# Routed experts: the scatter's loop order is exchanged, and a block's token rows come by indirect DMA from a DRAM scratch

### What is the reference?

```python
logits = xt @ wr + br
probs = softmax(logits)
topv, topi = top_k(probs, 2)
topv = topv / topv.sum(-1)
comb = sum(one_hot(topi, 8) * topv)          # tokens x experts
for e in range(8):                            # 1024 -> 1408 -> 1024
    out = out + comb[:, e:e+1] * ((silu(xt @ wg[e]) * (xt @ wu[e])) @ wd[e])
```

### What was edited?

The scatter's two loops change places: for each group g the four row groups j follow each other, the four banks are all closed in the last round, and the wait for `acc_done`, which had the same value for every j, stands once ahead of them. The gather by one-hot matmuls goes, with `sm` and `tab`. ACT writes `hn_tok` so that the 256 columns of each strip j lie together; SP stores it to a DRAM scratch of 1280 rows of 1 KB (token times 4 plus j). DVE computes for each of up to 42 groups and 128 partitions which scratch row belongs there (`source`), by one more small set of matmuls on PE. For each block, DVE copies that block's three columns of `source` to `now`, POOL issues three indirect DMAs (128 rows of 1 KB each) into `picked`, and DVE transposes `picked` into `xg`.

```diff
 # SP, ahead of its loop over blocks
+            for t, m in enumerate(TT):
+                e.wait_ge(hn_part, 2 * t + 2)
+                e.dma_start(rows_d[t * 4 * P:(t * P + m) * 4, :].rearrange("(p j) d -> p (j d)", j=4), hn_tok[0:m, t, :]
+                            ).then_inc(rows_out, 16)
             e.wait_ge(routed, 1)
...
 # POOL
+            def pick(n):
+                e.wait_ge(now_ready, n + 1)
+                e.sem_inc(now_seen, 1)
+                for g in range(NG):
+                    e.indirect_dma_start(out=picked[:, g, :], out_offset=None, in_=rows_d[:, :],
+                                         in_offset=bass.IndirectOffsetOnAxis(ap=now[:, g:g + 1], axis=0)
+                                         ).then_inc(picked_landed, 16)
+            e.wait_ge(rows_out, 48)
+            pick(0)
+            e.wait_ge(routed, 1)
+            last = e.value_load(nbi[0:1, 1:2], min_val=NE - 1, max_val=NBLK - 1)
+            with e.Fori(0, last) as b:
+                pick(b + 1)
...
 # PE
-            def gather(n):
...
+            e.wait_ge(r_dve, 3)
+            for n in range(2):
+                for t, m in enumerate(TT):
+                    hit = R_HIT + (3 * n + t) * P
+                    inn = R_IN + (3 * n + t) * NBLK * NG
+                    mm = e.matmul(ps[0][:, 0:NBLK * NG], route[0:m, hit:hit + P], route[0:m, inn:inn + NBLK * NG],
+                                  start=n + t == 0, stop=n + t == 3)
+            mm.then_inc(r_pe, 1)
             e.wait_ge(routed, 1)
             last = e.value_load(nbi[0:1, 1:2], min_val=NE - 1, max_val=NBLK - 1)
             e.wait_ge(hn_part, 6)
-            gather(0)
-            e.wait_ge(r_dve, 3)
+            e.wait_ge(r_dve, 4)
...
             def scatter(n, h):
-                for j in range(4):
-                    i = 2 * j + h
-                    e.wait_ge(acc_done, n * 8 + 4 * (h + 2))
-                    for g in range(NG):
+                e.wait_ge(acc_done, n * 8 + 4 * (h + 2))
+                for g in range(NG):
+                    for j in range(4):
                         mm = e.matmul(ps[4 + j][:, 0:T], y[32 * j:32 * j + 32, g, h * P:(h + 1) * P],
                                       wt[32 * j:32 * j + 32, g, :], start=g == 0, stop=g == NG - 1)
-                    mm.then_inc(sc_done, 1)
+                        if g == NG - 1:
+                            mm.then_inc(sc_done, 1)
...
-                if more:
-                    e.wait_ge(acc_done, b * 8 + 16)
-                    gather(b + 1)
 # DVE, routing (set-up of iota32, segs and lane, ten short operations before the logits, is left out)
-            for n in range(2):
-                ins = e.tensor_tensor(tab[:, n, :, :], ...)
-            link(ins)
-            link(e.tensor_scalar(tab[:]..., -1.0, None, ALU.add))
-            pick(0, 3)
+            NS = NBLK * NG
+            link(e.tensor_tensor(d6, R(R_V, 6).unsqueeze(2).broadcast_to([P, 6, NS]), segs..., ALU.subtract))
+            link(e.tensor_scalar(R(R_IN, 6 * NS), R(R_D, 6 * NS), 0.0, None, ALU.is_ge))
+            link(e.scalar_tensor_tensor(out=R(R_IN, 6 * NS), in0=R(R_D, 6 * NS), scalar=float(GS),
+                                        in1=R(R_IN, 6 * NS), op0=ALU.is_lt, op1=ALU.mult))
+            link(e.tensor_tensor(R(R_X, 6 * NS), R(R_IN, 6 * NS), R(R_D, 6 * NS), ALU.mult))
+            link(e.tensor_reduce(R(R_A, 6), R(R_X, 6 * NS)..., AX.X, ALU.add))
+            for q in range(6):
+                ins = e.tensor_scalar(R(R_HIT + q * P, P), iota32[:], R(R_A + q, 1), lane[:, q % 3:q % 3 + 1],
+                                      ALU.is_equal, ALU.mult)
+            ins.then_inc(r_dve, 1)
+            e.wait_ge(r_pe, 4)
+            link(e.tensor_scalar(source[:], ps[0][:, 0:NS], lane[:, 4:5], None, ALU.add))
+            e.tensor_copy(now[:], source[:, 0:NG]).then_inc(now_ready, 1)
...
 # DVE, blocks
             def tokens(n):
+                e.wait_ge(picked_landed, n * 48 + 48)
                 for g in range(NG):
-                    e.wait_ge(g_done, n * 3 + (g + 1))
-                    e.transpose(xg[:, g, :, :]..., ps[4 + g][:, 0:DW]).then_inc(xs_ready, 1)
+                    e.transpose(xg[:, g, :, :]..., picked[:, g, :]).then_inc(xs_ready, 1)
+            def follow(n):
+                e.wait_ge(xs_ready, n * 3)
+                e.tensor_copy(now[:], source[:, bass.ds(n * 3, 3)]).then_inc(now_ready, 1)
...
             def expert(b, more):
+                if more:
+                    follow(b + 1)
                 add(b, 0)
                 add(b, 1)
                 weights(b)
-                if more:
-                    pick(b + 1, b * STEPS + 12)
```

More of the change, by code:

```diff
@@ L187, in build @@
         xg = place("xg", [P, NG, NT, GS], F32, o_s)
[L188 to L191, removed]
+        slotid = place("slotid", [P, NBLK * NG], F32, o_s + 3072)
+        blk96 = place("blk96", [P, NBLK], F32, o_s + 3072 + 192)
+        source = place("source", [P, NBLK * NG], I32, o_s + 3072 + 256)
+        now = place("now", [P, NG], I32, o_s + 3072 + 448)
+        lane = place("lane", [P, 8], F32, o_s + 3072 + 480)
+        iota32 = place("iota32", [P, P], F32, o_e + 5120 + 3840)
+        segs = place("segs", [P, NBLK * NG], F32, o_e + 5120 + 3840 + 512)
+        assert o_e + 5120 + 3840 + 704 <= 229344
+        assert o_s + 3072 + 512 <= o_arena
         row = place("row", [P, 4, T], F32, o_e)
         wt = place("wt", [P, NG, T], F32, o_e + 5120)
-        sm = place("sm", [P, 3, CAP], F32, o_e + 5120 + 3840)
-        assert o_e + 5120 + 3840 + 1152 <= 229344 and o_e >= o_v
+        assert o_e + 5120 + 3840 <= 229344 and o_e >= o_v
+        picked = place("picked", [P, NG, DW], F32, o_tmp)
+        rows_d = nc.dram_tensor("token_rows", (T * 4, DW), F32, kind="Internal").ap()
         y = place("y", [P, NG, DW], F32, o_csil)
@@ L274, in build @@
         moe_step = sem("moe_step")
-        s_ready = sem("s_ready")
-        g_done = sem("g_done")
+        rows_out = sem("rows_out")
+        now_ready = sem("now_ready")
+        now_seen = sem("now_seen")
+        picked_landed = sem("picked_landed")
         xs_ready = sem("xs_ready")
@@ L353, in build @@
         R_REL, R_M, R_V = 560, 720, 768
+        R_D, R_IN, R_X, R_HIT = 800, 1056, 1312, 1568
         block = ctx.enter_context(nc.Block())
@@ L719, in product, with expert @@
                 mm.then_inc(m_done, 1)
-            def expert(b, more):
+            def expert(b):
                 e.wait_ge(g_landed, b * 64 + 64)
@@ L750, in _ @@
             with e.Fori(0, last) as b:
-                expert(b, True)
-            expert(last, False)
+                expert(b)
+            expert(last)
             nblk = last + 1
@@ L976, in _ @@
             last = e.value_load(nbi[0:1, 1:2], min_val=NE - 1, max_val=NBLK - 1)
-            e.wait_ge(r_pe, 4)
-            e.activation(row[:, :, TP:T], ps[0][:, 0:4 * 64].rearrange("p (n t) -> p n t", n=4), ACT.Copy
+            e.wait_ge(r_pe, 5)
+            e.activation(row[:, :, TP:T], ps[2][:, 0:4 * 64].rearrange("p (n t) -> p n t", n=4), ACT.Copy
                          ).then_inc(rows_ready, 1)
@@ L1317, in _ @@
             link(e.tensor_reduce(pm, rest, AX.X, ALU.add))
-            link(e.tensor_scalar(pm, pm, 1.0, None, ALU.add))
-            link(e.tensor_scalar(slotid[:], ct("iota", P)[:, 0:NBLK * NG], float(GS), pm, ALU.mult, ALU.add))
+            link(e.tensor_tensor(iota32[:].rearrange("p (q c) -> p q c", c=GS), ct("iota", P)[:, 0:GS].unsqueeze(
+                1).broadcast_to([P, 4, GS]), ct("iota", P)[:, 0:GS].unsqueeze(1).broadcast_to([P, 4, GS]), ALU.max))
+            link(e.tensor_scalar(segs[:], ct("iota", P)[:, 0:NBLK * NG], float(GS), 1.0, ALU.mult, ALU.add))
+            link(e.tensor_scalar(slotid[:], segs[:], pm, None, ALU.add))
+            link(e.tensor_tensor(R(R_REL, P), ident, ct("iota", P), ALU.mult))
+            link(e.tensor_reduce(lane[:, 0:1], R(R_REL, P), AX.X, ALU.add))
+            link(e.tensor_tensor(lane[:, 4:5], lane[:, 0:1], pm, ALU.subtract))
+            link(e.tensor_scalar(lane[:, 4:5], lane[:, 4:5], 1.0 / GS, None, ALU.mult))
+            link(e.tensor_scalar(lane[:, 0:1], lane[:, 0:1], 4.0, None, ALU.mult))
+            for t in (1, 2):
+                ins = e.tensor_scalar(lane[:, t:t + 1], lane[:, 0:1], 4.0 * P * t, None, ALU.add)
+            link(ins)
             link(e.memset(R(R_P, 24), 0.0))
@@ L1385, in pick @@
[L1385 to L1395, removed]
@@ new lines, in _ @@
+            link(e.tensor_tensor(R(R_X, 6 * NS), R(R_IN, 6 * NS), R(R_D, 6 * NS), ALU.mult))
+            link(e.tensor_reduce(R(R_A, 6), R(R_X, 6 * NS).rearrange("p (q n) -> p q n", n=NS), AX.X, ALU.add))
+            for q in range(6):
[4 more added lines that the diff above has]
+            link(e.tensor_scalar(source[:], ps[0][:, 0:NS], lane[:, 4:5], None, ALU.add))
```

29 lines of the change are left out of this document (10 added, 19 removed).

### What does the profiler show before the change?

The page is one execution under the profiler, slowest core; times in us unless marked ns, Lnnn a source line. Parts: engine busy times, 40 slices in busy tenths (PEclk is TensorE's granted clock), DMA queues, the critical chain, the costliest instruction groups (busy, mean ns, idle before and its releaser), DMA issues.

```text
span 1618.4 us, 30077 instructions
## 1 busy us (share of the span) xinstructions
PE 1431.7 (88%) x12898; PEld 1115.6 (69%) x12898; DVE 904.6 (56%) x1611; ACT 440.5 (27%) x669; POOL 297.8 (18%) x118
## 2 busy tenths in 40 slices
PE   4899994589899999969999358969999999999996
PEld 2698793589798999959979358944554554455554
DVE  3487999876544443358999978552213212321223
ACT  4233562143433332243455224320000000000001
POOL 1366574000000000037848400000000000000000
PEclk9899997799999999979999779969999999999997
DMA  9766533825476654454434563663898798879830
GB/s 390 205 238 242 174 118 103 67 83 208 174 307 234 256 200 123 138 92 144 157 105 130 94 67 99 237 250 107 323 336 302 295 350 301 303 294 375 289 150 33
DMA packets 168291, 327.54 MB, mean 202 GB/s; under 512 B 58000, under 2 KB 133136, under 8 KB 160144
## 3 DMA queue, kind: packets, MB, share of 16 engines
q1 hardware_dynamic: 168208, 326.37, 61.0%
HBM read 322.52 MB, written 3.82 MB: 202 GB/s over the span
## 4 chain that ended last, share of the span: by engine, by line
PE 69%; DVE 27%; DMA 2%; ACT 1%; issue 1%; POOL 0%; SPq 0%; DVEq 0%; ACTq 0%
PE ps L717 16%; PE ps L513 10%; PE ps L515 10%; PE ps L514 10%; DVE ps L1062 8%; PE ps L744 8%; PE ps L706 5%; DVE prod L1083 4%; PE ps L555 3%; PE ps L682 3%; PE ps L539 2%; DVE v L1084 2%; PE ps L547 1%; DVE ps L1059 1%; DMA ada<-in_ada 1%
## 5 line engine op out<-in xcount | busy, mean ns | idle before, releaser
L513 PE MATMUL ps<-xn_hi,whi 128*128 128x320 f32 x1248 | 393.8, 316 | 36.9 <-DVE xn_lo L1010 33.8
L483 POOL TENSOR_TENSOR wlo<-raw,whi 128x1024 fp32r<-128x1024 f32 x104 | 292.7, 2834 | 620.7 <-ACT whi L777 620.6
L514 PE MATMUL ps<-xn_lo,whi 128*128 128x320 f32 x1248 | 388.7, 311 | 0.0
L515 PE MATMUL ps<-xn_hi,wlo 128*128 128x320 f32 x1248 | 388.6, 311 | 0.0
L777 ACT ACTIVATE whi<-raw 128x1024 fp32r<-128x1024 f32 x210 | 221.3, 1056 | 231.2 <-PE ps L515 174.8
L513 PEld LDWEIGHTS ps<-xn_hi,whi 128*128 128x128 f32 x1248 | 237.1, 190 | 55.4 <-issue 34.9
L514 PEld LDWEIGHTS ps<-xn_lo,whi 128*128 128x128 f32 x1248 | 237.5, 190 | 0.2
L515 PEld LDWEIGHTS ps<-xn_hi,wlo 128*128 128x128 f32 x1248 | 237.2, 190 | 0.0
L1010 DVE TENSOR_TENSOR wlo<-raw,whi 128x1024 fp32r<-128x1024 f32 x106 | 128.8, 1222 | 146.4 <-ACT whi L777 146.3
L1431 DVE TENSOR_TENSOR acc<-acc,ps 128x320 f32<-128x320 f32 x80 | 39.1, 488 | 262.1 <-PE ps L706 262.1
L1062 DVE SCALAR_TENSOR_TENSOR ps<-upad,cols,ps 128x256 f32<-128x256 f32 x464 | 183.5, 480 | 0.0
(11 more groups left out here) (219 smaller groups left out, 1643.4 us busy)
## 6 DMA issues: line engine op xcount, KB each, us to landing
raw<-in_stream SPq DMA_DIRECT2D x210, 512.0 KB, 3.6
gbuf<-in_moe SPq DMA_DIRECT2D x36, 1408.0 KB, 12.8
dbuf<-in_moe SPq DMA_DIRECT2D x36, 1408.0 KB, 10.2
ubuf<-in_moe SPq DMA_DIRECT2D x36, 1408.0 KB, 14.8
ada<-in_ada SPq DMA_DIRECT2D x24, 2048.0 KB, 8.2
out_cc<-upad SPq DMA_DIRECT2D x18, 120.0 KB, 11.8
wrg<-in_wrg SPq DMA_DIRECT2D x2, 1024.0 KB, 21.3
upad<-in_cc SPq DMA_DIRECT2D x16, 120.0 KB, 3.5
```

Source lines behind the costliest of these rows:

```text
L483: e.tensor_tensor(wlo[:, s, :], raw[:, s, :], whi[:, s, :].bitcast(F32), ALU.subtract).then_inc(lo_pool, 1)
L513: e.matmul(out, w[0], x2[0], start=start, stop=False)
L514: e.matmul(out, w[0], x2[1], start=False, stop=False)
L515: return e.matmul(out, w[1], x2[0], start=False, stop=stop)
```

### How long did it take before?

| | |
|---|---|
| median of three runs | 1616.24 us |
| the profiled execution | 1620.2 us, span 1618.4 us |
| PE busy | 1431.7 us (88%) |
| DVE busy | 904.6 us (56%) |
| ACT busy | 440.5 us (27%) |
| POOL busy | 297.8 us (18%) |
| granted TensorE clock, mean | 0.940 |
| DMA | 327.54 MB, mean 202 GB/s |

### What happened to the run time?

The kernel now needs 4.5% less time.

The changed kernel takes 1541.97 us (median of four runs, 1540.55 to 1545.22) beside 1614.57 us for the kernel before (four runs, 1611.88 to 1617.59): ratio 0.9553, 95% interval 0.9528 to 0.9577. The profiled execution took 1540.55 us, span 1538.7, so 79.7 us less than the profiled one before. Lines such as L729 are now those of the changed kernel: scatter L729, gate and up product L741, down product L765.

What follows compares the result with a forecast made beforehand. PE, busy 55.12 of 55.12 us per block, was taken as the bound. Gather -36.5, scatter -33.3, start +2, end -2.3 make -70.1 us: 1620.2 to 1550.1 profiled, 1546 against the median; range 1533 to 1580.

Steps and rivals of the forecast that it cites:

- The gather: Between up and down product: eight gathers of 4.56 us leave PE, 36.5 us saved, nothing new waits.
- the 44 in hand: In a block: token rows are wanted some 44 us after `now` is written, so their transfers cost 0.
- Rival 4: In every block: indirect transfers not done in time, needing over 44 us for three; above 1600 us, chance 2%.
- The scatter: In the nine blocks: row groups run beside each other, 1.9 us instead of 3.75, 18 times, 33.3 us saved.
- Rivals 2 and 3: Scatter: 2, no gain, 1563 to 1581 us, 10%; 3, slower as group changes wait, 1635 to 1685 us, 4%.
- rival 1: In the blocks: the weight fetch becomes the bound and PE waits for gate weights; 1557 to 1583 us, chance 12%.
- the spare of 11 us: At the weight fetch: gate weights arrive 11 us before they are wanted, so that much lag would not reach PE.
- The start: Before the first gate product: longer DVE routing and row matmuls at the lower clock, +2 us in all.
- The fear that each indirect issue holds DVE: At the start: if POOL's gather issues held DVE as its memset did, the chain would be up to 6 us later.
- The end: The last two lone scatters: 0.4 us saved at the first, 1.9 at the second, together 2.3.

Runs made afterwards that it cites:

- the pairs: Changed kernel with the scatter in two halves, row groups 0 and 1 alternating, then 2 and 3: 1559.15 us in one run.
- the run with four sets: Changed kernel with every indirect transfer issued four times, three into spare buffers nobody reads, DVE waiting for all twelve: 1561.2 us, ratio 0.9657.
- the second profile: Profile from running the changed kernel again, unedited, as reference for later runs: 1541.13 us, ratio 0.9538 against the kernel before.

### Why was the prediction right?

**The gather: right.** Nothing new waits between up and down; the saving per block is 4.70 us with the shorter down product. The gathers are issued where the forecast put them and are done long before they are wanted. POOL's and DVE's timelines of the changed kernel, and its DMA issues (what, queue, count, KB each, median us from issue to landing):

```profile
1130.01 0.94 POOL L527 DMA_INDIRECT picked<-token_rows,now  x1 [34.15 <-DVE now L1455]
1131.26 0.95 POOL L527 DMA_INDIRECT picked<-token_rows,now  x1 [0.30 <-issue]
...
1173.97 0.55 DVE L1492 STREAM_TRANSPOSE hT<-gsil 128x352 f32<-128x352 f32 x1
1174.44 1.05 DVE L1450 STREAM_TRANSPOSE xg<-picked 128x256 f32<-128x256 f32 x3
```

```profile
dbuf<-in_moe SPq DMA_DIRECT2D x36, 1408.0 KB, 14.6
...
picked<-token_rows,now POOLq DMA_INDIRECT x27, 5.9
```

Three issues 1.25 us apart and 5.9 us to land make some 8.4 us, against the 44 in hand. The transposes follow the last hT with no wait for `picked`. Rival 4 was nowhere near.

**The scatter: right**, 1.83 measured for 1.9; eighteen savings of 1.92 give 34.6 us (33.3 forecast), which with eight gathers (36.5) and eight shorter down products (1.1; the last one took 14.29 in both kernels) is the -72.3 but for 0.1. The gate product's column groups were the right nearest row: 24 x 0.27 = 6.5 us (an estimate of one row group's steps in a row) are done in 1.83, 3.5 at once. The Trainium skill (TensorE: Matmul & The Clock Gate, Part 3) gives 3.07 for four row tiles; the 3.5 from this trace decides here; by an estimate from the page the nine blocks would have been 11 us longer. The reason that the prediction gave for the old 3.75, that the next group starts while the last instructions of the one before still stream, was too simple: it starts with the third of six already, and 0.64 us are lost at each of three moves, as the starts and the pairs showed. Rivals 2 and 3 fall with the 1.83.

**The weights (rival 1): right that they don't decide, by less than the prediction gave them.** It had 46.2 us of pure transfer and 1.1 for the rows, 47.3, beside a block of 46.9, and let the spare of 11 us cover the lag. The 46.2 does not follow from its own words (48.5 less twice 2 us is 44.5), and no run measured those 2 us of start-up. By the rate of the run with four sets the transfers need 46.3 in all, rows included, and the block took 46.57, so there was no lag to cover, and by that estimate 0.3 us of room. This was the nearest of the rivals, as one more MB per block shows.

**The start: +3.0 for +2 (+1.4 in the second profile), the way to the row matmuls longer than forecast.** The five linked operations and the six hits took 3.8 us (3.45 forecast), the hit matmuls 3.27 (2.5, though half of 3.08 us at half the clock would already be 3.1), so what DVE does behind them came 5.6 us later than in the kernel before (4.4), and the row matmuls began only 0.55 us earlier, counted from the norm, than before (1.8). They took 5.65 us (5.3), and the gate product behind them was 0.97 longer than before (7.60; some 1.6 were forecast). The granted clock was 0.50 (1.2 GHz) in the hit and the row matmuls and 0.64 on average in the gate product; PE came to each out of idleness. The token rows were in `xg` at 1087.4, 4 us before they could decide. The fear that each indirect issue holds DVE, as the memset does, came to nothing: DVE's short operations beside an issue took 0.17 to 0.18 us, as elsewhere. The Trainium skill (SBUF — State Buffer, SBUF: two separate sides) has the lock of a port pair; the memset's row agrees with it so far as POOL holds DVE; that DVE holds POOL no row here shows, and in no row of an indirect issue is one engine held by the other.

**The end: the term that was mis-sized**, -5.0 for -2.3. The last scatter was put at 3.4 us, half of its old 6.74, as if it met the lower clock again. It ran 1.93, and two windows over the lone scatters' end have a clock of 1.00, where the kernel before had 0.50 from 1594 on until past its last scatter. It goes with the order of the scatter: the lone ones are at 1.93 and 1.93 also in the run with the new order alone, at 3.83 and 6.33 in the run with the transfers alone. Why the clock held in the one and fell in the other is not settled.

```profile
1516.00:1518.00 2.00, 0.25 (x8) 0.16 (x8) 1.68 (x4) 0.00 (x0) 0.00 (x0) 1.00 0.00 0
1518.00:1520.00 2.00, 1.74 (x24) 0.97 (x24) 0.24 (x1) 0.00 (x0) 0.00 (x0) 1.00 0.00 0
```

The four adds take 1.68 us together, 0.42 each; the forecast had used 0.49, a single row's duration, part of which the next one overlaps. Of the 2.7 us by which the stretch beat its forecast, 1.5 are the last scatter, 0.6 the adds, and 0.6 lie behind them, in the last residual and norm, which the forecast left alone.

### What carries over to other kernels?

Where several row or column groups of the array can work side by side, let consecutive matmuls go to different groups and close all accumulations in the last round; here the gain could be read beforehand from a product that already alternates. When work leaves the engine that fills a stage, set the bytes of the stage against the best rate that a window of the trace shows, since the next bound may be a few tenths of a microsecond away: here, by that estimate, further savings on PE in the blocks would be worth almost nothing until the weights shrink or move faster (no run saved more there). Work moved into a wait hides only as long as the wait lasts, so shortening the wait afterwards gives nothing unless its cover shrinks too.

### What had not been expected of the hardware

- One scatter of 24 instructions over four row groups costs 1.83 us, and 0.64 us more for each time that the order moves on from row groups it is done with: the next group's first instruction starts together with the third of six.
- The core kept 379 to 382 GB/s over whole blocks, where its two stretches of weight fetching had shown 347 and 378 before.
- An indirect transfer of 128 rows of 1 KB keeps POOL busy for 0.95 us (the first one 1.10), follows the one before after 1.25, and held no DVE operation.
- A POOL memset of 2.23 us held one DVE operation on 3 elements per partition until it ended (2.02 us instead of 0.17) where it began first; a DVE reduction that started 0.02 us behind the memset was not held (0.18).
